# Input projections of a two-layer attention step run in bulk per head group, over more PSUM banks

## The chip, the cores and the metric

The kernel runs on all 8 cores of one Trainium2 chip (two dies of four cores). Each core takes two of the sixteen prompt sequences and one of the eight sample streams; nothing is exchanged. The metric is the device time in microseconds of the slowest core. PE is the matmul engine (its weight loads are PEld), DVE the vector, ACT the scalar and POOL the general engine, SP the one that issues most DMAs. Each engine works through its own queue in program order.

## What is computed

Two layers over `x_prompt` (16 x 2048 x 1024) and over `x_sample` (8 x 16 x 1024, each with a cache of 2048 keys and values):

```
h = rms_norm(x, norm_g)
q, k, v, gate = split(h @ w_in)                       # 1024 -> 4 x 1024
layer 0: q, k = rms_norm per 64 features; two softmax maps per head with ALiBi,
         chunk-causal; a = p1 - lam * p2; o = rms_norm(a @ v)
layer 1: stick-breaking: z = q.k/8; log_keep = log(1 - sigmoid(z));
         a = exp(log_sigmoid(z) + sum of log_keep over later keys); o = a @ v
x = x + (o * silu(gate)) @ w_out                      # k and v are outputs too
```

## The kernel before

`Prog` records every operation with the slots (buffers) it reads and writes, keeps one list per engine in the order of the calls, and sets semaphore waits from the slots. So the order of the calls is the order in each engine's queue, and one slot per PSUM bank (`PS[0]` to `PS[7]`, 512 floats wide) means that a bank's next writer waits for its last reader.

For each sequence and layer `phase_a` normalizes x and writes its transpose `hT`. Then come eight groups (`NG = 8`) of 128 features: one head of layer 0, two heads of layer 1. A group has three parts.

*Input projection*, `in_proj_tasks`: a list of small pieces for each step of 512 tokens (4 steps in a prompt). `mm_proj` (line 425) is eight accumulating 512-column matmuls of `w_in` with `hT`, once each for q, k and gate, all into bank 6. Layer 0: `norm_a` squares on ACT (446) and averages on PE (448) into bank 7, `norm_b` and `norm_c` are Ln and Exp on ACT (452, 456), `q0_c` writes the normalized q to `qpad` (DVE, 462), `k0_c1` the normalized k to a buffer (DVE, 468), `k0_c` casts it on POOL and transposes it on PE (478) into bank 7, `k0_d` copies that out for the k output. The gate takes three ACT operations (430, 434, 438) and a multiplication on DVE (442). `v0_mm` (510) is 32 matmuls of 128 columns into bank 7, `v0_evac` copies them out. Layer 1: `q1_b` (500) and `k1_b` (505) evacuate q and k on DVE, and `kv1_mm` (537) computes k and v by token, two tiles at a time, 16 matmuls of 256 columns into bank 6, which `kv1_evac` (544) copies out.

*Attention*, `attn0` or `attn1`: 72 steps in 8 blocks of 256 queries, as a software pipeline of 3 or 5 stages (`run_pipeline`). Layer 0: scores (702) in banks 0 and 1, exponentials (723), output (735) in banks 2 and 3, sums (738) in bank 4; at a block's end `epilogue` evacuates (763, 772) and puts pieces in `fg`. Layer 1: scores (848) in banks 0 to 2, two ACT operations (863, 865), suffix sums (875), the carry of all columns (879) into bank 3 (`CB`), two DVE additions (882, 890), exponential (904), output (914) in bank 4 or 5.

*Output projection*, `out_proj_member` (624, 627): two matmuls per 128 queries into one bank (5 or 7), each added to x on DVE before the next. A group ends with `flush_fg`, so PE goes through the last of these with a DVE addition between each two.

In the main loop the projection of group 0 is run by itself. That of group g+1 is put in the queue `bg`, and `run_pipeline` takes pieces of it, evenly spread over the ticks of group g's attention. q, k, v and gate of a group are double buffered by the parity of `widx`, as are the weights `wi`; `load_w(widx + 2)` issues the weight loads of the group after next on POOL's queue. In the sample stage `in_proj_tasks` also loads the V cache (POOL) and transposes the K cache in four chunks (415, 418) that pass through the three `stg` buffers (loads on SP's queue).

Of the kernel before, what the change touches and what calls it, by code (L numbers as in the profile page):

```python
# [10 lines left out]
ALU = mybir.AluOpType  # L11
# [10 lines left out]
NEGBIG = -30000.0  # L22
OPT_SUMO = False
# [174 lines left out]
def build_program():  # L198
# [27 lines left out]
    with ExitStack() as es:  # L226
# [164 lines left out]
        def in_proj_tasks(seq, layer, g, widx):  # L391
# [6 lines left out]
            AUX = 7 if layer == 0 else 6  # L398
# [6 lines left out]
            if seq.sample:  # L405
# [4 lines left out]
                def cache_chunk(c4):  # L410
                    sidx = next_stg()
                    P.dma("sp", stg[sidx][:, :].rearrange("p (a b) -> p a b", b=128),
                          ckv[:, c4 * 4:c4 * 4 + 4, g * 128:(g + 1) * 128], writes=[STG[sidx]])
                    for i4 in range(4):
                        P.op("pe", lambda e, i4=i4: e.transpose(
                            ps[AUX][:, i4 * 128:(i4 + 1) * 128], stg[sidx][:, i4 * 128:(i4 + 1) * 128], identf[:, :]),
                            reads=[STG[sidx], CONST], writes=[PS[AUX]])
                    P.op("dve", lambda e: e.tensor_copy(out=kTs[:, c4 * 512:(c4 + 1) * 512], in_=ps[AUX][:, :]),
                         reads=[PS[AUX]], writes=[KT[st_]])
# [25 lines left out]
            def norm_a(nt, sqi, PJ):  # L445
                P.op("act", lambda e: e.activation(out=w16[sqi][:, :nt], in_=ps[PJ][:, :nt], func=AF.Square),
                     reads=[PS[PJ]], writes=[W16[sqi]])
                P.op("pe", lambda e: e.matmul(ps[AUX][:, :nt], c16[:, C_BO:C_BO + 128], w16[sqi][:, :nt],
                                              start=True, stop=True), reads=[W16[sqi], CONST], writes=[PS[AUX]])

            def norm_b(nt):
                P.op("act", lambda e: e.activation(out=w32[IL][:, :nt], in_=ps[AUX][:, :nt], func=AF.Ln, bias=EPS),
                     reads=[PS[AUX]], writes=[W32[IL]])

            def norm_c(nt):
                P.op("act", lambda e: e.activation(out=w32[IR][:, :nt], in_=w32[IL][:, :nt], func=AF.Exp, scale=-0.5),
                     reads=[W32[IL]], writes=[W32[IR]])

            def q0_c(t0, nt, PJ):
                for c in range(2):  # L460
# [3 lines left out]
                        in1=w32[IR][r0:r1, :nt], op0=ALU.mult, op1=ALU.mult),  # L464
                        reads=[PS[PJ], SC, W32[IR]], writes=[QP[st_]])

            def k0_c1(t0, nt, PJ):
                P.op("dve", lambda e: e.scalar_tensor_tensor(
                    out=w32[IK][:, :nt], in0=ps[PJ][:, :nt], scalar=sc[:, GK:GK + 1], in1=w32[IR][:, :nt],
                    op0=ALU.mult, op1=ALU.mult), reads=[PS[PJ], SC, W32[IR]], writes=[W32[IK]])  # L470

            def k0_c(t0, nt, tk):
# [4 lines left out]
                for i4 in range(ntile):  # L477
                    P.op("pe", lambda e, i4=i4: e.transpose(
                        ps[AUX][:p_, i4 * 128:(i4 + 1) * 128], w32[IK][:, i4 * 128:i4 * 128 + p_], identf[:, :]),
                        reads=[W32[IK], CONST], writes=[PS[AUX]])  # L480

            def k0_d(t0, nt):
# [3 lines left out]
                P.op("dve", lambda e: e.tensor_copy(out=stg[si_][:p_, :ntile * 128], in_=ps[AUX][:p_, :ntile * 128]),  # L486
                     reads=[PS[AUX]], writes=[STG[si_]])
# [528 lines left out]
```

How the kernel before makes its waits and increments, by code:

```python
            def body(eng, items=items, e=e):  # L183
                for waits, fn in items:
                    for key, val in waits:
                        eng.wait_ge(self._semof(key), val)
                    if fn is None:
                        continue
                    if isinstance(fn, tuple):
                        _, out, in_, slot = fn
                        eng.dma_start(out=out, in_=in_).then_inc(slot.dma_sem, 16)
                    else:
                        fn(eng).then_inc(self.sem[e], 1)
```

## Time and profile before

| | us |
|---|---|
| median of 3 runs | 6871.57 (6809.54 to 6893.54) |
| the profiled execution | 6844.43 |
| its span on the slowest core | 6842.9 |
| PE busy | 4384.8 (64%) |
| PE weight loads | 2366.0 (35%) |
| ACT busy | 3649.4 (53%) |
| DVE busy | 3180.0 (46%) |
| POOL busy | 317.3 (5%) |

The stages of the profiled core, from the starts of the score matmuls: first sequence layer 0 groups 203.7 to 1550.2, layer 1 1731.9 to 3143.6; second sequence 3341.4 to 4708.4 and 4889.1 to 6338.8; sample stream from 6376.7 to the end. Between two stages lie the end of the last group, `phase_a` and group 0's projection. "Busy" counts an instruction from start to end; matmuls overlap one another, so a batch is read from its start to its end. A bracket at the end of a timeline row is the idle time of that engine ahead of it and what ended it. The granted clock is that of PE as a share of 2.4 GHz; 0.5 is 1.2 GHz.

### The profile page before, as it was taken

The page shows a single profiled execution, that of the slowest core. Times are in us where ns is not written, and L with a number is a line of the kernel's source. Part 1 is how long each engine was busy: PE and PEld are TensorE (multiplying, and loading weights), DVE is VectorE, ACT ScalarE, POOL GpSimd, SP SyncE. Part 2 cuts the span into 40 slices and gives each one's busy share as a digit, 9 for nine tenths or more (in the row PEclk, how much of TensorE's full clock was granted, in tenths as well). Part 3 has the DMA queues.
Part 4 walks back from the last instruction along what each step waited for, and adds up shares of the span by engine and source line. Part 5 has one row for each costly group of instructions (what it writes and reads, how often), then busy time and mean ns, then how long its engine had stood idle before and what let it go on. Part 6 is the DMA issues. An engine that isn't in the chain of part 4 may idle for free.

```text
span 6842.9 us, 88976 instructions; the slowest of 8 cores (6777.7 to 6842.9 us)
## 1 busy us (share of the span) xinstructions
PE 4384.8 (64%) x25384; PEld 2366.0 (35%) x25384; DVE 3180.0 (46%) x5364; ACT 3649.4 (53%) x7028; POOL 317.3 (5%) x536
## 2 busy tenths in 40 slices
PE   3666666664777777764566666664677777776445
PEld 2333333342333333322333333443333333332233
DVE  2333333332676666674233333333466666666223
ACT  2444444452677676775344444444366677767223
POOL 0000000000000000000000000000000000000010
PEclk9888888886999899996788888777887899878555
DMA  3100000000111001011100000000100000002554
GB/s 80 24 21 21 19 21 21 21 16 7 24 21 21 18 21 21 19 47 71 25 21 19 21 21 21 19 22 1 24 21 19 19 21 21 12 19 57 97 93 79
DMA packets 273076, 199.10 MB, mean 29 GB/s; under 512 B 43584, under 2 KB 257344, under 8 KB 272608
## 3 DMA queue, kind: packets, MB, share of 16 engines
q0 software_dynamic: 89856, 71.31, 7.3%
q1 hardware_dynamic: 182752, 122.11, 6.0%
q8 instruction: 226, 3.70, 0.2%
q14 instruction: 242, 1.98, 0.1%
HBM read 180.46 MB, written 84.21 MB: 39 GB/s over the span
## 4 chain that ended last, share of the span: by engine, by line
PE 50%; DVE 21%; ACT 14%; issue 11%; DMA 3%; DVEq 1%; POOL 0%; ACTq 0%; SPq 0%; POOLq 0%
PE ps L425 13%; DVE sb_x_sb L627 6%; PE ps L624 5%; PE ps L537 4%; PE ps L735 4%; PE ps L738 3%; PE ps L702 3%; PE ps L875 3%; DVE sb_w32all L890 3%; PE ps L914 3%; PE ps L879 2%; DVE sb_w32all L882 2%; DMA sb_stg<-ck 2%; PE ps L848 2%; ACT sb_w32all L863 2%
## 5 line engine op out<-in xcount | busy, mean ns | idle before, releaser
L627 DVE TENSOR_TENSOR sb_x_sb<-ps,sb_x_sb 128x512 f32<-128x512 f32 (+1 forms) x1056 | 727.1, 689 | 802.6 <-PE ps L624 630.0
L425 PE MATMUL ps<-sb_hT,sb_wi 128*128 128x512 bf16 (+1 forms) x3456 | 972.6, 416 | 159.5 <-DVE sb_qpad L500 68.5
L904 ACT ACTIVATE sb_w<-sb_w32all 128x512 bf16<-128x512 f32 (+1 forms) x1152 | 670.5, 582 | 690.7 <-DVE sb_w32all L882 605.7
L723 ACT ACTIVATE sb_w<-ps,sb_cf 128x512 bf16<-128x512 f32 (+2 forms) x1152 | 702.9, 617 | 574.1 <-PE ps L702 442.5
L624 PE MATMUL ps<-sb_wo,sb_w 128*128 128x512 bf16 (+1 forms) x1056 | 464.8, 440 | 816.5 <-DVE sb_x_sb L627 667.8
L882 DVE TENSOR_TENSOR sb_w32all<-ps,sb_w32all 128x512 f32<-128x512 f32 (+1 forms) x1152 | 729.3, 633 | 481.6 <-PE ps L875 212.9
L865 ACT ACTIVATE sb_w<-sb_w32all 128x512 bf16<-128x512 f32 (+1 forms) x1288 | 758.4, 589 | 120.8 <-ACT sb_w32all L863 3.5
L863 ACT ACTIVATE sb_w32all<-ps 128x512 f32<-128x512 f32 (+1 forms) x1288 | 694.4, 539 | 174.3 <-PE ps L853 148.0
L875 PE MATMUL ps<-sb_w,sb_c 128*128 128x512 bf16 (+1 forms) x1288 | 496.6, 386 | 229.8 <-ACT sb_w L865 218.8
L890 DVE TENSOR_TENSOR sb_w32all<-ps,sb_w32all 128x512 f32<-128x512 f32 (+1 forms) x1016 | 631.4, 621 | 2.3 <-PE ps L914 0.6
L735 PE MATMUL ps<-sb_w,sb_Vb 128*128 128x256 bf16 (+2 forms) x2312 | 513.7, 299 | 91.2 <-ACT sb_w L723 83.3
L702 PE MATMUL ps<-sb_qpad,sb_kT 128*128 128x128 bf16 (+2 forms) x4624 | 543.5, 236 | 0.0
L425 PEld LDWEIGHTS ps<-sb_hT,sb_wi 128*128 128x128 bf16 x3456 | 337.9, 110 | 542.8 <-issue 394.9
L914 PE MATMUL ps<-sb_w,sb_Vb 128*128 128x512 bf16 (+1 forms) x1288 | 496.5, 386 | 41.7 <-ACT sb_w L904 39.9
L848 PE MATMUL ps<-sb_qpad,sb_kT 128*128 128x256 bf16 (+2 forms) x2576 | 507.8, 280 | 8.6 <-ACT sb_w L901 7.4
L738 PE MATMUL ps<-sb_w,sb_c 128*128 128x512 bf16 (+1 forms) x1288 | 507.2, 394 | 0.0
L879 PE MATMUL ps<-sb_w,sb_c 128*128 128x512 bf16 (+1 forms) x1152 | 442.4, 384 | 75.1 <-DVE sb_w32all L890 67.9
L624 PEld LDWEIGHTS ps<-sb_wo,sb_w 128*128 128x128 bf16 (+1 forms) x1056 | 105.7, 100 | 1095.9 <-issue 1088.9
L702 PEld LDWEIGHTS ps<-sb_qpad,sb_kT 128*128 128x128 bf16 (+1 forms) x4624 | 419.6, 109 | 182.4 <-issue 76.4
L848 PEld LDWEIGHTS ps<-sb_qpad,sb_kT 128*128 128x128 bf16 (+1 forms) x2576 | 253.1, 104 | 271.9 <-issue 149.7
L789 PE MATMUL ps<-sb_w,sb_c 128*128 128x256 bf16 (+1 forms) x136 | 43.4, 319 | 465.5 <-ACT sb_w L787 418.4
L537 PE MATMUL ps<-sb_wi,sb_hT 128*128 128x256 bf16 (+1 forms) x2112 | 314.2, 300 | 37.2 <-DVE sb_gT L442 28.4
(78 smaller groups left out, 4784.9 us busy)
## 6 DMA issues: line engine op xcount, KB each, us to landing
sb_wi<-win POOLq DMA_DIRECT2D x48, 1024.0 KB, 9.4
sb_x_sb<-xp SPq DMA_DIRECT2D x32, 512.0 KB, 16.6
k0p<-sb_stg SPq DMA_DIRECT2D x64, 256.0 KB, 2.3
v0p<-sb_stg SPq DMA_DIRECT2D x64, 256.0 KB, 2.3
k1p<-sb_stg SPq DMA_DIRECT2D x128, 128.0 KB, 1.9
v1p<-sb_stg SPq DMA_DIRECT2D x128, 128.0 KB, 1.9
yp<-sb_x_sb SPq DMA_DIRECT2D x32, 512.0 KB, 2.6
sb_stg<-ck SPq DMA_DIRECT2D x64, 256.0 KB, 5.7
```

The costliest lines, as they stand in the source:

```text
L425: P.op("pe", lambda e, kc=kc: e.matmul(ps[PJ][:, :nt], wb[:, kc, col0:col0 + 128], hT[:, kc, t0:t0 + nt], start=(kc == 0), stop=(kc == 7)) ...
L624: P.op("pe", lambda e, half=half: e.matmul(ps[yb][:nq, :], w16[otile][:, c0:c0 + nq], wo[widx % 3][:, half * 512:(half + 1) * 512], start= ...
L627: P.op("dve", lambda e, half=half: e.tensor_tensor(out=x_sb[:nq, tq, half * 512:(half + 1) * 512], in0=ps[yb][:nq, :], in1=x_sb[:nq, tq, h ...
L702: P.op("pe", lambda e, col=col, kt=kt, c=c, qc=qc: e.matmul(ps[sbk][:pk, col:col + nq_], kTs[:, kt * 128:kt * 128 + pk], qp[c][:, qc], sta ...
L723: P.op("act", lambda e: e.activation(out=w16[eb][:pk, r0:r1], in_=ps[sbk][:pk, r0:r1], func=AF.Exp, bias=st["bias"][:pk, :]), reads=[PS[sb ...
L735: P.op("pe", lambda e, kt=kt, m=m, ob=ob: e.matmul(ps[ob][:, 0:2 * nq_], Vs[:pk, kt, :], w16[eb][:pk, m * 2 * nq_:(m + 1) * 2 * nq_], star ...
L738: P.op("pe", lambda e: e.matmul(ps[4][:, r0:r1], c16[:pk, C_ONE:C_ONE + 128], w16[eb][:pk, r0:r1], start=st["sfirst"], stop=st["slast"]), ...
L848: P.op("pe", lambda e, h=h: e.matmul(ps[ab][:pk, h * nqt:(h + 1) * nqt], kTs[:, kt * 128:kt * 128 + pk], qp[h][:, q0:q0 + nqt], start=(h = ...
L863: P.op("act", lambda e: e.activation(out=w32[eb][:pk, :n2], in_=ps[ab][:pk, :n2], func=AF.Exp), reads=[PS[ab]], writes=[W32[eb]])
L865: P.op("act", lambda e: e.activation(out=w16[spb][:pk, :n2], in_=w32[eb][:pk, :n2], func=AF.Ln, bias=1.0), reads=[W32[eb]], writes=[W16[spb]])
L882: P.op("dve", lambda e: e.tensor_tensor(out=w32[tb][:pk, :n2], in0=ps[ab][:pk, :n2], in1=w32[ra][:pk, :n2], op=ALU.add), reads=[PS[ab], W3 ...
L890: P.op("dve", lambda e: e.tensor_tensor(out=w32[rb][:, :n2], in0=ps[CB][:, :n2], in1=w32[ra][:, :n2], op=ALU.add), reads=[PS[CB], W32[ra]] ...
```

## The change

All pieces of a group's input projection are run at once, ahead of that group's own attention; `bg` stays empty. Within a step of 512 tokens all matmuls come first (q, k, gate, v or k/v by token), then the ACT and DVE work. q, k and gate rotate over banks 0 to 3; layer 0's mean squares use banks 4 and 5 in turn, its transposes bank 6, its v bank 7; layer 1's token pairs use banks 4 and 5. The norm of q and that of k have a buffer each (`IL`, `IR`). In attention, layer 0's output banks alternate between (2, 3) and (6, 7) from block to block, and layer 1's carry between banks 3 and 6 from step to step. The sample stage's cache transposes alternate between banks 6 and 7.

```diff
@@ cache_chunk
+                    tb_ = 6 + c4 % 2
-                            ps[AUX][:, i4 * 128:(i4 + 1) * 128], stg[sidx][:, i4 * 128:(i4 + 1) * 128], identf[:, :]),
+                            ps[tb_][:, i4 * 128:(i4 + 1) * 128], stg[sidx][:, i4 * 128:(i4 + 1) * 128], identf[:, :]),
@@ in_proj_tasks
-            AUX = 7 if layer == 0 else 6
+            AUX = 7
+            TRB = 6
+            msb = [4, 5]
...
-            pjs = [4, 6] if (layer == 0 and OPT_SUMO) else [6]
+            pjs = [0, 1, 2, 3]
...
+                pq, pk_, pg = next_pj(), next_pj(), next_pj()
+                A(mm_proj, t0, nt, 0, pq, 0, 8)
+                A(mm_proj, t0, nt, 128, pk_, 0, 8)
+                A(mm_proj, t0, nt, 384, pg, 0, 8)
                 if layer == 0:
...
+                    for i4 in range(ntile):
+                        A(v0_mm, t0, i4, p_)
+                    mq, mk = next_ms(), next_ms()
+                    A(norm_a, nt, ISQ[0], pq, mq)
+                    A(norm_a, nt, ISQ[1], pk_, mk)
+                    A(gate_a, t0, nt, pg)
+                    A(norm_b, nt, mq, IL)
+                    A(norm_c, nt, IL)
+                    A(norm_b, nt, mk, IR)
+                    A(norm_c, nt, IR)
+                    A(v0_evac, t0, nt)
+                    A(q0_c, t0, nt, pq, IL)
+                    A(k0_c1, t0, nt, pk_, IR)
+                    A(gate_c, t0, nt, pg)
                     A(k0_c, t0, nt, tk)
                     A(k0_d, t0, nt)
                 else:
...
+                    kbs = []
                     for i2 in range(0, ntile, 2):
                         n2 = min(2, ntile - i2)
+                        kb = 4 + (i2 // 2) % 2
                         for j in range(n2):
+                            A(kv1_mm, t0, i2 + j, j, p_, kb)
+                        kbs.append((i2, n2, kb))
+                    A(gate_a, t0, nt, pg)
+                    A(q1_b, t0, nt, pq)
+                    A(k1_b, t0, nt, tk, pk_)
+                    for (i2, n2, kb) in kbs:
+                        A(kv1_evac, t0, i2, n2, p_, kb)
+                    A(gate_c, t0, nt, pg)
@@ attn0
-                        ob = 2 + m
+                        ob = st["blk"]["ob"][m]
@@ attn1, s3
-            CB = 3
+                CB = (3, 6)[i % 2]
@@ the main loop
-                for t in in_proj_tasks(seq, layer, 0, widx):
-                    t()
                 for g in range(NG):
+                    for t in in_proj_tasks(seq, layer, g, widx):
+                        t()
                     load_w(widx + 2)
-                    if g + 1 < NG:
-                        bg.extend(in_proj_tasks(seq, layer, g + 1, widx + 1))
```

`gate_a` now holds the three ACT operations that were `gate_a`, `gate_b1` and `gate_b2`.

## Rows read from the trace of the kernel before

**Rows 1.** The page: its head, and the chain that ended last by engine.
```profile
span 6842.9 us, 88976 instructions; the slowest of 8 cores (6777.7 to 6842.9 us)
...
PE 50%; DVE 21%; ACT 14%; issue 11%; DMA 3%; DVEq 1%; POOL 0%; ACTq 0%; SPq 0%; POOLq 0%
```

**Rows 2.** Windows (stretch, its us, engines' busy us, clock, DMA): mixed groups and lone ones.
```profile
203.70:1431.60 1227.90, 793.00 (x5603) 483.43 (x5601) 408.57 (x673) 574.83 (x1036) 82.65 (x128) 0.84 0.10 21
1431.60:1550.20 118.60, 74.14 (x543) 48.99 (x541) 37.33 (x64) 60.44 (x106) 5.22 (x8) 0.84 0.05 8
1731.90:2999.10 1267.20, 911.31 (x4370) 420.14 (x4368) 866.54 (x1400) 898.17 (x1596) 33.91 (x72) 0.91 0.10 21
2999.10:3143.60 144.50, 90.69 (x389) 36.11 (x388) 103.40 (x167) 115.83 (x210) 0.55 (x1) 0.93 0.14 53
3341.40:4589.80 1248.40, 818.19 (x5604) 495.30 (x5602) 408.89 (x673) 575.33 (x1037) 82.67 (x128) 0.81 0.10 21
...
4889.10:6193.30 1304.20, 968.52 (x4371) 438.33 (x4369) 865.95 (x1400) 902.42 (x1596) 33.91 (x72) 0.84 0.10 20
```

**Rows 3.** Windows of group 0's separate projections: the first one, and all four.
```profile
118.00:203.70 85.70, 50.33 (x249) 23.95 (x250) 15.77 (x23) 22.04 (x36) 4.29 (x7) 0.78 0.07 22
...
sum 332.50, PE 198.47 PEld 96.44 DVE 63.16 ACT 58.39 POOL 14.18; mean PE 49.62 PEld 24.11 DVE 15.79 ACT 14.60 POOL 3.55
```

**Rows 4.** Score matmuls by line: durations, first to last start; mixed and lone group.
```profile
L702 PE MATMUL ps<-sb_qpad,sb_kT x272: 217/219/314, 1256.2 to 1418.3; 128*128 128x128 bf16 x136
...
L702 PE MATMUL ps<-sb_qpad,sb_kT x272: 217/219/314, 1431.6 to 1550.2; 128*128 128x128 bf16 x136
...
L848 PE MATMUL ps<-sb_qpad,sb_kT x144: 269/272/421, 2817.5 to 2987.3; 128*128 128x256 bf16 x144
...
L848 PE MATMUL ps<-sb_qpad,sb_kT x144: 269/271/421, 2999.1 to 3143.6; 128*128 128x256 bf16 x144
```

**Rows 5.** Timeline (start, length, engine, line) of group 0's projection in layer 1.
```profile
1656.60 3.57 PE L425 MATMUL ps<-sb_hT,sb_wi 128*128 128x512 bf16 x8 [1.74 <-DVE sb_qpad L500]
...
1661.12 1.89 PE L425 MATMUL ps<-sb_hT,sb_wi 128*128 128x512 bf16 x8 [0.94 <-DVE sb_kT L505]
1663.21 0.60 ACT L430 ACTIVATE sb_w32all<-ps 128x512 f32<-128x512 f32 x1 [13.14 <-PE ps L425]
...
1666.30 2.84 PE L537 MATMUL ps<-sb_wi,sb_hT 128*128 128x256 bf16 x16 [3.29 <-DVE sb_gT L442]
```

**Rows 6.** Timeline of group 0's projection in layer 0.
```profile
122.12 0.38 PE L448 MATMUL ps<-sb_w,sb_c 128*128 128x512 bf16 x1 [0.84 <-ACT sb_w L446]
122.65 0.60 ACT L452 ACTIVATE sb_w32all<-ps 128x512 f32<-128x512 f32 x1 [0.67 <-PE ps L448]
...
124.14 1.60 DVE L462 SCALAR_TENSOR_TENSOR sb_qpad<-ps,sb_sc,sb_w32all 64x512 bf16<-64x512 f32 x2 [6.39 <-ACT sb_w32all L456]
...
132.51 0.75 DVE L468 SCALAR_TENSOR_TENSOR sb_w32all<-ps,sb_sc,sb_w32all 128x512 f32<-128x512 f32 x1 [6.77 <-ACT sb_w32all L456]
...
133.51 1.09 PE L478 MATMUL ps<-sb_cf,sb_w32all 128*128 128x128 f32 x4 [2.63 <-DVE sb_w32all L468]
...
134.39 1.06 PE L425 MATMUL ps<-sb_hT,sb_wi 128*128 128x512 bf16 x2
```

**Rows 7.** What PE waited for ahead of line 879, 2999.1 to 3143.6 (us, times).
```profile
  DVE sb_w32all L890: 5.5, 6
```

**Rows 8.** Window of a stretch of layer 1 in the second sequence.
```profile
5145.00:5199.00 54.00, 41.27 (x186) 18.96 (x187) 36.78 (x60) 41.14 (x74) 0.80 (x2) 0.81 0.04 11
```

**Rows 9.** Timeline of a layer-0 sample group, and the window of the last one's attention.
```profile
6464.06 1.09 PE L415 MATMUL ps<-sb_cf,sb_stg 128*128 128x128 f32 x4
...
6475.12 1.09 PE L415 MATMUL ps<-sb_cf,sb_stg 128*128 128x128 f32 x4 [5.74 <-DMA sb_stg<-ck]
...
6484.60 0.18 PE L702 MATMUL ps<-sb_qpad,sb_kT 128*16 128x16 bf16 x1
...
6574.90:6582.10 7.20, 3.97 (x65) 3.10 (x64) 0.68 (x1) 4.28 (x16) 0.55 (x1) 0.50 1.13 249
```

More of the change, by code:

```diff
@@ L22 @@
 NEGBIG = -30000.0
+OPT_PJ2 = False
 OPT_SUMO = False
@@ L443, in gate_c, with norm_a, norm_b, norm_c @@
                                                       op=ALU.mult), reads=[PS[PJ], W32[IREC]], writes=[GT[st_]])
-            def norm_a(nt, sqi, PJ):
+            def norm_a(nt, sqi, PJ, MS):
                 P.op("act", lambda e: e.activation(out=w16[sqi][:, :nt], in_=ps[PJ][:, :nt], func=AF.Square),
                      reads=[PS[PJ]], writes=[W16[sqi]])
[L448 to L459, printed above, removed]
+                P.op("pe", lambda e: e.matmul(ps[MS][:, :nt], c16[:, C_BO:C_BO + 128], w16[sqi][:, :nt],
+                                              start=True, stop=True), reads=[W16[sqi], CONST], writes=[PS[MS]])
+            def norm_b(nt, MS, il):
+                P.op("act", lambda e: e.activation(out=w32[il][:, :nt], in_=ps[MS][:, :nt], func=AF.Ln, bias=EPS),
+                     reads=[PS[MS]], writes=[W32[il]])
+            def norm_c(nt, il):
+                P.op("act", lambda e: e.activation(out=w32[il][:, :nt], in_=w32[il][:, :nt], func=AF.Exp, scale=-0.5),
+                     reads=[W32[il]], writes=[W32[il]])
+            def q0_c(t0, nt, PJ, ir):
                 for c in range(2):
@@ L485, in k0_d @@
                 si_ = next_stg()
-                P.op("dve", lambda e: e.tensor_copy(out=stg[si_][:p_, :ntile * 128], in_=ps[AUX][:p_, :ntile * 128]),
-                     reads=[PS[AUX]], writes=[STG[si_]])
+                P.op("dve", lambda e: e.tensor_copy(out=stg[si_][:p_, :ntile * 128], in_=ps[TRB][:p_, :ntile * 128]),
+                     reads=[PS[TRB]], writes=[STG[si_]])
                 if seq.sample:
@@ L567, in next_pj, with next_ms @@
                 return b
+            def next_ms():
+                b = msb[nms[0] % 2]
+                nms[0] += 1
+                return b
             def A(f, *a):
                 tasks.append(lambda: f(*a))
-            for t0 in range(0, T, 512):
+            for bi_, t0 in enumerate(range(0, T, 512)):
                 nt = min(512, T - t0)
@@ L661, in attn0 @@
                 for a in range(0, 16, 2):
[L662 removed]
+                    blk = dict(q0=a * 128, members=[(a, 0, 128), (a + 1, 128, 128)], nq=128, nm=2,
+                               ob=[(2, 3), (6, 7)][(a // 2) % 2])
                     for d in range(0, a + 2):
```

76 lines of the change are left out of this document (19 added, 57 removed).

## Prediction

> **What bounds the kernel now.** I read the page first. The chain that ended last is half PE, a fifth DVE, a seventh ACT [rows 1]: no engine is simply full, and the answer must come from stages. Next the busy time by stretch. A prompt layer has eight groups. In groups 0 to 6 the attention of group g runs with the projection of group g+1 mixed in; group 7 has nothing to mix in. So the trace of before already holds both halves of the new kernel: attention alone (group 7) and a projection alone (group 0's, ahead of the attention). In layer 0 seven mixed groups take 1227.9 us, 175.4 each, and in layer 1 1267.2, 181.0 each [rows 2].
>
> Then I dated the groups by their score matmuls (272 in a layer-0 group, 144 in a layer-1 group) [rows 4]. A mixed layer-0 group runs from its first to its last score matmul in 162.1 us and 13.3 later the next one starts (1418.3 to 1431.6: last stages, epilogue, output projection). The lone group takes 118.6. In layer 1 it is 169.8 with a gap of 11.8, against 144.5 alone. The reader is to see that a mixed projection costs much less than a separate one: group 0's separate projections take 85.7 us for layer 0 and 332.5 for all four [rows 3], because each matmul batch there waits until its one bank has been evacuated.
>
> **The change, part by part.**
>
> *Removed, the mixing.* If attention alone takes what group 7 takes, and the gap stays (the flush at the end of a group is the same code), the seven groups of each prompt layer give back what they hold over 118.6 + 13.3 = 131.9 or 144.5 + 11.8 = 156.3. Layer 0: 1227.9 + 1248.4 - 14 x 131.9 = 629.7, or 45.0 a group. Layer 1: 1267.2 + 1304.2 - 14 x 156.3 = 383.2, or 27.4 a group [rows 2, 4]. The four separate projections of group 0 go as well: 332.5 [rows 3]. Together 1345.4 us leave.
>
> *Added, 16 bulk projections of layer 1.* Eight warm 512-column matmuls take 1.89 us and one takes 0.38, so they follow each other every (1.89 - 0.38)/7 = 0.216 us; cold it is 3.57 for eight [rows 5, 6]. A step of 512 tokens is 24 matmuls of 512 columns (q, k, gate) and 32 of 256 (k and v by token), as 40 of 512: 8.64 us. DVE needs two 0.69-us evacuations, q in two, k and the gate, all under 5 us, and ACT three of 0.6: both lie under PE now that q, k and gate rotate over banks 0 to 3 and the k/v pairs over 4 and 5. Nothing in the step makes PE wait. Four steps: 34.6. PE enters cold, since the output projection before it is four matmuls with a DVE add between each; one cold batch costs 3.57 - 1.89 = 1.7, two cost 3.4; I take 2.5, and 0.3 for the last evacuation. That is 37.4. The upper end is a projection that runs wholly at the granted clock of 0.81 that this core shows in a stretch of layer 1 [rows 8]: 34.6/0.81 + 2.5 = 45. The core was so in part of two stages, so I take 39.
>
> *Added, 16 bulk projections of layer 0.* PE work of a step is q, k, gate (24 of 512 columns), v (32 of 128, as 8) and two mean-square matmuls: 34 x 0.216 = 7.3 us. But this step ends in a wait. The k transposes need the normalized k, and they stand in PE's queue ahead of the next step's first matmul. I lay it out from the start of a step. Gate matmuls end at 5.35. ACT takes them 0.2 later (1663.01 to 1663.21) and does three gate operations at 0.70 each [rows 5]: 7.65. Then Ln, Exp for q and Ln, Exp for k, 0.60 to 0.63 each [rows 6]: 10.2. DVE does q in two (1.60) from 9.1 to 10.7, then k (0.7): 11.4. The transposes start 0.2 later at 11.6 and hold PE 0.88 until the next batch may go (133.51 to 134.39) [rows 6]: a step lasts 12.4 warm, with PE idle for 4.2 of it. In group 0's projections idle times of 3.3 us (1663.01 to 1666.30) go with a granted clock of 0.78 on average [rows 3, 5], so I expect one cold spell a step; at one cold batch it costs 1.7, at two 3.4, and I take 1.9: 14.3, four steps 57 us. Bounds: no cold spell but the first, 51; two cold batches each, 63.
>
> *Bank 6 beside 3 for the carry matmul (line 879).* In the lone layer-1 group PE waits for the carry's reader 5.5 us in six places [rows 7], near output projections. ACT, busy for 115.8 of the 144.5 us [rows 2], mostly goes on meanwhile. Bounds 0 and 5.5 a group; I take 2, nearer nothing: -32 over 16 groups.
>
> *Output banks (2,3)/(6,7) in layer 0.* A new block's first output matmul waits for ACT's exponentials, and after the epilogue's mean square for ACT again; the evacuation of the old banks is done by then, and the bank of the sums (4) still is one. 0.
>
> *Weights and caches.* The load of group g+2's weights is still issued when group g's projection has been read, now ahead of a whole attention: hidden. On SP's queue the three first cache chunks are still fetched under the previous attention; the fourth reuses the first's buffer. In a sample group of layer 0 PE waits 5.7 us for it, until 6475.1, 11.1 after the first transposes; from then to the last scores it is 9.5 [rows 9]. After the change the wait stays, four steps of attention that ran ahead of it do not, and behind it come a chain of some 5 us (transposes, projections, norms; an estimate from the 0.2 to 0.3-us operations there) and the 7.2 of attention alone [rows 9]: 12.2, so +3 a group. On POOL's queue the V cache of the next group now follows this group's epilogue instead of preceding its attention; it has the chunk wait to land. If the fourth chunk comes 5 us sooner, since fewer loads are beside it, the sign turns. 14 groups: +42 or -28, and I take +25.
>
> **Sum.** 16 x (57 + 39) = 1536, less 1345.4: +191; -32; +25: +184. On the span of 6842.9 this is 7027. That execution took 6844.4, and the median of the three runs is 27 above it: 7055 us, 2.7% slower. With all low ends it is 16 x 88.4 - 1345 - 88 - 28 = -47, with all high ones 16 x 108 - 1345 + 42 = +425.
>
> **The rivals.**
>
> *A. About as fast.* The cold spells in layer 0 are short and the carry bank gives most of its 5.5. 16 x (51 + 38) - 1345 = +79, less 70, plus 25: +34, 6905 us. For it: the interleaved kernel also pays for its clock (0.84 and 0.81 in the mixed layer-0 stretches [rows 2]), and bursts of matmuls may be granted more. Against it: the 4.2 us of idle PE in each step. Chance 0.29.
>
> *B. Slower by more: dense projections lower the clock.* Every layer-1 projection at 0.81 (45) and layer 0 with two cold batches (63): 16 x 108 - 1345 - 32 + 25 = +376, 7248. For it: this core did fall to 0.81 in a busy stretch [rows 8]. Against it: the first layer-1 stage, with PE busy for 911 of 1267 us, kept a mean of 0.91 [rows 2]. Chance 0.1. The Trainium skill (TensorE: Matmul & The Clock Gate, The HAM clock gate) has a chip-wide current limit that holds a die near this value once three of its cores run dense matmuls; the row of 0.81 agrees in size, and by that rule this rival would be the likeliest.
>
> *C. Faster, the other side.* The projection runs at PE's own pace in both layers because the rotated banks let every evacuation overlap: layer 0 at 4 x (7.3 + 0.9) = 33, layer 1 at 35. 16 x 68 - 1345 = -257, 6610. It decides below a pair of 1345 - 137 = 1208/16 = 75.5 us (with my +25 and -32 set aside). For it: in group 0 the single bank is what PE waits for [rows 5]. Against it: the banks do nothing about the transposes, which wait for a chain of ACT and DVE, not for a bank. Chance 0.07. The Trainium skill (Perfetto Trace Analysis, Optimizing Tensor Performance) asks for just this: independent matmul groups should rotate through banks so that evacuation overlaps the next group. By that rule alone C would be the forecast; the trace agrees that a single bank stalls a separate projection, yet not that the mixed one does.
>
> *D. The forecast,* separate projections with one stall a step in layer 0: 0.54.
>
> **How the numbers follow.** The forecast's own range is +120 to +260, 6990 to 7130. The range for 8 in 10 cuts C and the far ends of A and B: 6930 to 7210. About 2% (137 us) is what a measurement here tells from no change. Faster by more: C, 0.07. Within: A and the lower edge of D, 0.31. Slower by more: most of D and B, 0.62.
>
> **What the changed profile would show.** Groups of 190 us in layer 0 (118.6 + 13.3 + 57) and 195 in layer 1, with score matmuls from first to last in about 118.6 and 143 in every group. In layer 0's projections four idle times of PE of some 4 us, released by DVE's normalized k, and none such in layer 1's. Granted clock of 0.7 to 0.85 in layer 0's projections, near 1 in layer 1's after the first microseconds. No wait of the carry matmul for DVE. I am wrong if attention alone is not what group 7 shows, if the transposes' wait is short or hidden, or if layer 1's projections take far from 39 us.

## The result: 0.8% slower, not 2.7%

| | before | changed |
|---|---|---|
| median of all runs, us | 6849.8 (42 runs) | 6945.6 (41 runs) |
| ratio, changed over before | | 1.0081, 95% interval 1.0054 to 1.0107 |
| profiled execution, core 0, us | 6786.8 | 6842.9 |

The forecast was 7055 (2.7% slower), with a range from 6930. A change of 0.8% is some 55 us. In many runs of both kernels one die shows a lower granted clock and takes some per cent longer (in the profiled one of the changed kernel 1.6%), so the ratio leaves such runs out, and I read core 0 of the other die, in both kernels. Spans and granted clocks by die, first before, then changed:

```profile
die 0 (median of its cores): 6790.8 us, clock 0.832
die 1 (median of its cores): 6831.9 us, clock 0.815
```
```profile
die 0 (median of its cores): 6861.1 us, clock 0.852
die 1 (median of its cores): 6968.2 us, clock 0.803
```

Core 0 is 56 us longer than before, in line with the ratio, but it is the shortest core of its die in the changed kernel: cores 1 and 3 are 62 and 66 us longer than before, core 2 is 103. The surplus of core 2 lies in layer 0's groups (1442.3 and 1436.2 us for the two sequences, against core 0's 1419.0 and 1421.1). What follows is core 0's account, to some tens of us.

First the stages of core 0, cut at score matmuls: layer 0, layer 1, and the stretches between (end of the last group, `phase_a`, group 0's projection), and last the sample stage with the last prompt group's end. Windows, columns as in [rows 2]. Before:

```profile
199.30:1545.70 1346.40, 851.60 (x6033) 532.74 (x6142) 446.24 (x737) 634.59 (x1142) 88.10 (x136) 0.84 0.10 20
1545.70:1727.30 181.60, 82.00 (x360) 50.34 (x364) 52.71 (x64) 45.09 (x99) 3.48 (x8) 0.65 0.04 10
1727.30:3142.30 1415.00, 990.14 (x4666) 457.83 (x4757) 970.54 (x1567) 1013.86 (x1806) 34.59 (x73) 0.91 0.10 24
...
6279.80:6786.70 506.90, 227.56 (x2101) 159.16 (x2099) 140.52 (x503) 137.56 (x697) 45.76 (x75) 0.50 0.55 91
```
Changed:
```profile
168.90:1587.90 1419.00, 869.41 (x6034) 538.93 (x6142) 449.41 (x736) 654.60 (x1142) 88.31 (x135) 0.84 0.09 19
1587.90:1725.00 137.10, 69.87 (x360) 48.28 (x364) 51.73 (x63) 44.74 (x99) 3.48 (x8) 0.64 0.04 12
1725.00:3209.10 1484.10, 970.39 (x4667) 458.24 (x4757) 982.40 (x1567) 1004.42 (x1805) 34.59 (x73) 0.94 0.10 23
...
6411.50:6842.80 431.30, 242.91 (x2102) 169.10 (x2099) 142.51 (x503) 140.09 (x697) 45.73 (x75) 0.52 0.66 107
```

The stretch to the first score matmul is 30 us shorter, layer 0's eight groups 73 longer, the stretch to layer 1 44 shorter, layer 1's 69 longer. Over both sequences the four group stretches grow by 283 us and the four stretches ahead of them shrink by 152: the prompts cost +132. Then the last row: 506.9 became 431.3. The sample stage gives back 76, and +56 is left. My sum had +159 for the prompts and +25 for the sample stage. So of the 128 us that I was off, 27 lie in the prompts and 101 in the sample stage.

Inside a prompt group the plan held in the main. Score matmuls of one layer-0 and one layer-1 group, which answer to the lone groups of [rows 4] (118.7 and 143.5 us from first to last):

```profile
L701 PE MATMUL ps<-sb_qpad,sb_kT x272: 216/219/314, 353.7 to 472.4; 128*128 128x128 bf16 x136
...
L845 PE MATMUL ps<-sb_qpad,sb_kT x144: 269/272/421, 1916.0 to 2059.5; 128*128 128x256 bf16 x144
```

All 32 groups look like this: 116 to 122 us in layer 0, 142 to 144 in layer 1. A projection takes 53.6 to 56.9 us (forecast 57) and 36.1 to 37.7 (forecast 39). The step of layer 0, timeline of the second group's projection:

```profile
311.94 0.63 PE L479 MATMUL ps<-sb_cf,sb_w32all 128*128 128x128 f32 x4 [3.84 <-DVE sb_w32all L469]
...
312.40 7.03 PE L430 MATMUL ps<-sb_hT,sb_wi 128*128 128x512 bf16 x24
...
323.23 1.60 DVE L463 SCALAR_TENSOR_TENSOR sb_qpad<-ps,sb_sc,sb_w32all 64x512 bf16<-64x512 f32 x2 [1.14 <-ACT sb_w32all L457]
...
324.86 0.75 DVE L469 SCALAR_TENSOR_TENSOR sb_w32all<-ps,sb_sc,sb_w32all 128x512 f32<-128x512 f32 x1
...
325.76 0.63 PE L479 MATMUL ps<-sb_cf,sb_w32all 128*128 128x128 f32 x4 [4.11 <-DVE sb_w32all L469]
...
326.22 7.03 PE L430 MATMUL ps<-sb_hT,sb_wi 128*128 128x512 bf16 x24
```

Line 479 holds the k transposes, 469 the normalized k. The chain that I laid out is there: q in two (1.60), k, 0.15 later the transposes, and PE idle for 3.8 to 4.2 us ahead of them (I had 4.2). From one batch to the next it is 13.8. The 24 matmuls behind the wait took 7.03 us in 34 of the 48 steps that have a step ahead of them, 6.5 to 6.65 in seven and 7.39 in one; in six they took 5.34, the time at the full clock, after the same wait:

```profile
526.46 0.63 PE L479 MATMUL ps<-sb_cf,sb_w32all 128*128 128x128 f32 x4 [3.84 <-DVE sb_w32all L469]
526.92 5.34 PE L430 MATMUL ps<-sb_hT,sb_wi 128*128 128x512 bf16 x24
```

Six us from the start of such a batch have a granted clock of 0.72 at 312.40 and of 1.00 at 526.90. What PE waited for, over the whole of core 0 of the changed kernel (us in total, times, longest):

```profile
PE ps L873 <- ACT sb_w L862: 578.0, 814, 1.8
...
PE ps L479 <- DVE sb_w32all L469: 247.3, 64, 4.2
...
PE ps L420 <- DMA sb_stg<-ck: 28.0, 14, 3.4
```
and before, where 415 is the line of the cache transposes and 879 that of the carry:
```profile
PE ps L415 <- DMA sb_stg<-ck: 107.6, 30, 7.3
...
PE ps L879 <- DVE sb_w32all L890: 70.1, 99, 1.3
```

All 64 steps of the layer-0 prompt projections wait for k, 247 us together. The wait for cache chunks fell from 107.6 to 28.0, by about what the sample stage gained (experiments 3 and 8 test it). Nobody waits for the carry's bank any more, and yet, as the experiments show, nothing came of it.

### The profile page after: what moved, and what is told of

Read it like the earlier page. It is cut to its first block, busy times and chain, and to the rows that moved or that the text cites. A ratio compares the mean times of both kernels' runs of the same rounds, so it can differ in the third digit from the quotient of the medians.

```text
span 6979.0 us, 89733 instructions; the slowest of 8 cores (6842.9 to 6979.0 us)
## 1 busy us (share of the span) xinstructions
PE 4411.0 (63%) x24966; PEld 2439.3 (35%) x25384; DVE 3212.2 (46%) x5364; ACT 3672.2 (53%) x7028; POOL 319.9 (5%) x536
## 4 chain that ended last, share of the span: by engine, by line
PE 44%; ACT 25%; DVE 16%; issue 11%; DMA 1%; ACTq 1%; DVEq 0%; another core or an unknown queue 0%; POOL 0%; SPq 0%; POOLq 0%
PE ps L430 12%; DVE sb_x_sb L625 7%; ACT sb_w32all L860 6%; PE ps L622 6%; ACT sb_w L902 5%; PE ps L734 5%; ACT sb_w L862 5%; PE ps L701 4%; PE ps L538 4%; PE ps L737 3%; PE ps L873 2%; ACT sb_w L722 2%; DVE sb_w32all L880 2%; PE ps L374 2%; PE ps L845 1%
## 5 line engine op out<-in xcount | busy, mean ns | idle before, releaser
L430 PE MATMUL ps<-sb_hT,sb_wi 128*128 128x512 bf16 (+1 forms) x3390 | 847.8, 413 | 11.7 <-DVE sb_hT L383 5.6
L873 PE MATMUL ps<-sb_w,sb_c 128*128 128x512 bf16 (+1 forms) x1288 | 494.4, 384 | 560.5 <-ACT sb_w L862 545.4
L860 ACT ACTIVATE sb_w32all<-ps 128x512 f32<-128x512 f32 (+1 forms) x1288 | 692.3, 538 | 38.0 <-PE ps L845 33.2
L734 PE MATMUL ps<-sb_w,sb_Vb 128*128 128x256 bf16 (+2 forms) x2312 | 558.4, 322 | 111.7 <-ACT sb_w L722 76.6
L701 PE MATMUL ps<-sb_qpad,sb_kT 128*128 128x128 bf16 (+2 forms) x4624 | 589.1, 251 | 16.2 <-issue 7.7
L701 PEld LDWEIGHTS ps<-sb_qpad,sb_kT 128*128 128x128 bf16 (+1 forms) x4624 | 456.3, 118 | 213.9 <-issue 137.5
L430 PEld LDWEIGHTS ps<-sb_hT,sb_wi 128*128 128x128 bf16 x3456 | 356.6, 111 | 469.2 <-issue 283.5
L737 PE MATMUL ps<-sb_w,sb_c 128*128 128x512 bf16 (+2 forms) x1176 | 502.0, 428 | 0.0
L912 PE MATMUL ps<-sb_w,sb_Vb 128*128 128x512 bf16 (+1 forms) x1192 | 462.3, 388 | 53.5 <-ACT sb_w L902 47.6
L435 ACT ACTIVATE sb_w32all<-ps 128x512 f32<-128x512 f32 (+1 forms) x144 | 79.4, 552 | 721.8 <-PE ps L538 418.7
L877 PE MATMUL ps<-sb_w,sb_c 128*128 128x512 bf16 (+2 forms) x1136 | 440.0, 387 | 0.0
L873 PEld LDWEIGHTS ps<-sb_w,sb_c 128*128 128x128 bf16 x1288 | 128.1, 99 | 882.0 <-issue 865.3
L447 ACT ACTIVATE sb_w<-ps 128x512 bf16<-128x512 f32 (+1 forms) x144 | 79.4, 551 | 598.9 <-PE ps L430 598.2
```

What stands on the lines that cost most here:

```text
L430: P.op("pe", lambda e, kc=kc: e.matmul(ps[PJ][:, :nt], wb[:, kc, col0:col0 + 128], hT[:, kc, t0:t0 + nt], start=(kc == 0), stop=(kc == 7)) ...
L701: P.op("pe", lambda e, col=col, kt=kt, c=c, qc=qc: e.matmul(ps[sbk][:pk, col:col + nq_], kTs[:, kt * 128:kt * 128 + pk], qp[c][:, qc], sta ...
L734: P.op("pe", lambda e, kt=kt, m=m, ob=ob: e.matmul(ps[ob][:, 0:2 * nq_], Vs[:pk, kt, :], w16[eb][:pk, m * 2 * nq_:(m + 1) * 2 * nq_], star ...
L737: P.op("pe", lambda e: e.matmul(ps[4][:, r0:r1], c16[:pk, C_ONE:C_ONE + 128], w16[eb][:pk, r0:r1], start=st["sfirst"], stop=st["slast"]), ...
L860: P.op("act", lambda e: e.activation(out=w32[eb][:pk, :n2], in_=ps[ab][:pk, :n2], func=AF.Exp), reads=[PS[ab]], writes=[W32[eb]])
L873: P.op("pe", lambda e: e.matmul(ps[ab][:pk, :n2], c16[:pk, C_NT:C_NT + pk], w16[spb][:pk, :n2], start=False, stop=True, skip_group_check=T ...
```

## Experiments

Times of experiments are compared by ratios to the kernel before, and stages by core 0 of each profiled execution. Line numbers move by a few lines from kernel to kernel.

### 1. The k transposes one step later

```diff
+                    if late:
+                        A(k0_c, *late[0])
+                        A(k0_d, *late.pop(0)[:2])
...
-                    A(k0_c, t0, nt, tk)
-                    A(k0_d, t0, nt)
+                    A(k0_cast, t0, nt, tk)
+                    late.append((t0, nt, tk))
...
+            if late:
+                A(k0_c, *late[0])
+                A(k0_d, *late.pop(0)[:2])
```
The late pieces stand behind the next step's matmuls and ahead of its mean squares; those of the last step stand at the end of the projection. POOL's cast of k (`k0_cast`) stays where it was.

> The changed kernel, but the four k transposes of a step in layer 0 (and the copy behind them) are issued after the next step's matmuls; nothing is left out. Theory (the one stall of a step is PE waiting for the normalized k, about 4 us of the 13.8 that a step takes): three of four stalls go, a layer-0 projection falls from 55 us to 38 to 44, the whole by 170 to 270 us, to about 0.97 of the kernel before. Rival (the length is set by the clock, which falls and rises anyway, or by ACT's nine operations): projection above 50 us, less than 80 us in all.

Ratio 0.9775 (0.9679 to 0.9871); core 0 took 6673.0, 170 less than in the changed kernel (188 by the medians of the die, 6861.1 and 6672.7). PE in a layer-0 projection (line 481 is the transposes, 513 v), and its two waits there over the whole kernel:

```profile
303.34 3.61 PE L430 MATMUL ps<-sb_hT,sb_wi 128*128 128x512 bf16 x16 [1.32 <-DVE sb_qpad L463]
306.79 1.95 PE L513 MATMUL ps<-sb_wi,sb_hT 128*128 128x128 bf16 x32
308.58 0.61 PE L481 MATMUL ps<-sb_cf,sb_w32all 128*128 128x128 f32 x4
...
309.45 1.89 PE L430 MATMUL ps<-sb_hT,sb_wi 128*128 128x512 bf16 x8
312.94 3.61 PE L430 MATMUL ps<-sb_hT,sb_wi 128*128 128x512 bf16 x16 [1.60 <-DVE sb_qpad L463]
```
```profile
PE ps L430 <- DVE sb_qpad L463: 64.7, 48, 1.7
PE ps L481 <- DVE sb_w32all L469: 61.7, 16, 4.1
```

In three of four steps the transposes wait for nothing; the 16 waits left are those of the last step of each projection, which has no next one. A step is 9.6 us, and a layer-0 projection 43.1 instead of 55. Sixteen times 12 is 192 us, of which some 20 are lost again in attention groups about 1 us longer. Two things went: the idle time, and the cold matmuls behind it, for the first eight of a step now take 1.89 in all 48 cases. A wait of 1.3 to 1.7 us remains: the second accumulation of a step finds its bank still read by q's normalizing pass. The stall of 4 us in these steps is thus the cost of the order of pieces, not of the bulk form.

### 2. Attention's banks as before

```diff
-                               ob=[(2, 3), (6, 7)][(a // 2) % 2])
+                               ob=(2, 3))
...
-                CB = (3, 6)[i % 2]
+                CB = 3
```

> The changed kernel with the attention banks of before: the carry always in bank 3, the outputs of layer 0 always in banks 2 and 3. Theory (the carry bank is worth the difference between 144.5 and 143 us of attention, the output banks nothing): slower than the changed kernel by 20 to 30 us. Rival (all waits of the carry matmul, 5.5 us a group, lay on the path): by 80 to 90 us. Layer 0's attention stays at 118 us in both.

Core 0 took 6865.0 in its profiled execution against 6842.9, but the medians of the die are 6863.3 and 6861.1, and layer 1 is no longer: the eight groups of each sequence take 1484.5 and 1481.2 us, against 1484.1 and 1481.5. Waits of PE in this kernel (877 is the carry):

```profile
PE ps L873 <- ACT sb_w L862: 501.3, 872, 1.1
...
PE ps L877 <- DVE sb_w32all L888: 86.6, 111, 1.3
```

With one carry bank PE waits 86.6 us for it. With two it waits nothing there, and 76.7 more one line earlier, for ACT (501.3 to 578.0). The wait was covered: PE, without it, arrives sooner at an exponential that is not done. The theory of 20 to 30 us fell with its cause, although core 0's 22 us would fit its number. They lie in layer 0's two stages (1432.3 and 1436.0 against 1419.1 and 1421.1), where the carry bank is not used. Nor do they show an effect of the output banks: the cores of the same die show 1419 to 1442 us for these stages in the changed kernel and 1422 to 1439 here, and core 0 in experiment 6, which has the changed banks, 1432.2 and 1425.7.

### 3. Prompts mixed as before, sample stage as changed

The main loop takes the old interleaved pieces in prompts and the bulk ones in the sample stage:
```diff
+                CB = (3, 6)[i % 2] if seq.sample else 3
...
+                mixed = (not seq.sample) and layer in (0, 1)
+                    if mixed and g + 1 < NG:
+                        bg.extend(in_proj_mixed(seq, layer, g + 1, widx + 1))
```

> The prompts as before (projections mixed into the attention, the banks of before), the sample stage as in the changed kernel. Theory (the sample stage became shorter by itself, since the cache chunks are fetched while attention runs): 60 to 85 us faster than before, ratio about 0.99. Rival (the stage looked shorter because the cores came to it at another time): no difference from before.

Ratio 0.9856 (0.9797 to 0.9915); core 0 took 6718.9, 68 less than before. From the first score matmul of the sample stage to the end core 0 takes 396.1 us, against 469.2 before and 398.3 in the changed kernel. The gain of the sample stage, 73 us, comes alone and whole.

### 4. Unmixed only: old order of pieces, old banks

```diff
-                for t in in_proj_tasks(seq, layer, 0, widx):
-                    t()
                 for g in range(NG):
+                    for t in in_proj_tasks(seq, layer, g, widx):
+                        t()
                     load_w(widx + 2)
-                    if g + 1 < NG:
-                        bg.extend(in_proj_tasks(seq, layer, g + 1, widx + 1))
```

> The kernel before, with each group's projection run ahead of its own attention and nothing else changed: one bank for q, k and gate, one for the rest. Theory (the new banks and order are what makes a separate projection affordable): every projection takes the 80 to 86 us of group 0's, attention 118 and 144: 16 x 166 - 1345 = +1300 us or so, about 8150 us. Rival (the order of the work within a step matters little once it is separate): under +400 us.

8128 us in its one run, where the shortest run of the kernel before beside it took 6832: 19% slower. Projections take 85.4 to 87.3 us in layer 0 and 74.8 to 84.9 in layer 1, as group 0's did [rows 3]. So the four rotating banks and the matmuls issued first are together worth some 31 us a layer-0 group and 41 a layer-1 group; without them the bulk form is ruinous. No run parts the two. The Trainium skill (Perfetto Trace Analysis, Optimizing Tensor Performance) advises to rotate independent matmul groups through banks. This experiment is in line with it (85 us with one bank, 55 rotating, the order changed as well). Experiment 2 shows a case where a second bank brought nothing: 86.6 us of waits for the one bank went, and no time.

### 5. Group ends taken between the next projection's pieces

On top of experiment 1, the last output projection of a prompt group is issued piece by piece between those of the next projection:
```diff
@@ run_pipeline
-            flush_fg()
-            while bg:
-                bg.popleft()()
@@ the main loop
-                    for t in in_proj_tasks(seq, layer, g, widx):
+                    for ti, t in enumerate(in_proj_tasks(seq, layer, g, widx)):
                         t()
+                        if fg and ti >= 1 and not seq.sample:
+                            fg.popleft()()
+                    flush_fg()
```
In the sample stage of this kernel the mean square of a group's last output (bank 5) is overwritten by the next projection's before it is read, so part of the sample result is wrong; the prompts compute the same.

> e1_k_later, and in the prompts the pieces that end a group (mean square, output projection) are no longer flushed before the next group's projection, but taken one by one between its pieces from the second piece on. Theory (the 12.9 and 11.7 us between a group's last score matmul and the next projection are mostly waits of PE for DVE and ACT, which other matmuls can fill): 28 boundaries shorter by 5 to 9 us, 140 to 250 us faster than e1, near 0.95 of the kernel before. Rival (PE goes in order, so the waits only move in among the projection's matmuls): less than 60 us faster than e1.

Ratio 0.9727 (0.9666 to 0.9788); core 0 took 6602.6, 70 less than in experiment 1, between theory and rival. In layer 0 the time from the last score to the next projection falls from 12.9 to some 5, but the projection grows from 43.1 to some 47, since each DVE addition now stands between PE's batches:

```profile
285.96 0.38 PE L631 MATMUL ps<-sb_wo,sb_w 128*128 128x512 bf16 x1
287.28 0.38 PE L631 MATMUL ps<-sb_wo,sb_w 128*128 128x512 bf16 x1 [0.95 <-DVE sb_x_sb L634]
...
290.00 0.38 PE L631 MATMUL ps<-sb_wo,sb_w 128*128 128x512 bf16 x1 [1.89 <-DVE sb_x_sb L634]
```

From one group's scores to the next it is 52.3 instead of 56.0 in layer 0, 46.6 instead of 48.2 in layer 1. In layer 0 about half of what was moved is still waited for, in another place. In layer 1 nothing is gained: the attention of a group is 1.4 us longer (144.5 against 143.1), and its stages take 1482.2 and 1481.8 against 1481.1 and 1485.6.

### 6. Four staging buffers

```diff
-        NST = 3
+        NST = 4
```

> The changed kernel with four staging buffers in place of three, so that the fourth cache chunk does not wait for the first's transposes. Theory (PE's remaining wait of some 3 us for it in a sample group is all that is left of the loads): 15 groups shorter by 3 us, 35 to 50 us faster than the changed kernel. Rival (the V cache or the memory rate is late next): under 15 us.

Ratio 1.0034 (0.9991 to 1.0076), against 1.0081 of the changed kernel; the medians of die 0 are 6818.6 and 6861.1, 43 us apart. The sample stage from its first score matmul takes 361.8 instead of 398.3, and the wait of the cache transposes for DMA is gone:

```profile
PE ps L420 <- DMA sb_stg<-ck: 0.9, 3, 0.4
```

### 7. Experiment 1, with layer-1 prompt groups 1 to 7 mixed as before

> e1_k_later, but in the prompts' layer 1 groups 1 to 7 are projected inside the attention of the group before, as in the kernel before (carry bank 3 there). Theory (layer 1's attention leaves PE idle while ACT works, so that a mixed projection costs 25 us where a separate one costs 36.5): 14 groups shorter by about 11 us, 130 to 160 us faster than e1, about 0.957 of before. Rival (with the banks spread, mixed and separate cost the same): within 40 us of e1.

The edit takes `mixed` of experiment 3 for layer 1 only, with group 0 in bulk, and carry bank 3 in prompts. Ratio 0.9583 (0.9507 to 0.9659). Windows of the two layers of the first sequence, in experiment 1 and here:

```profile
156.20:1502.10 1345.90, 866.53 (x6143) 537.24 (x6142) 447.44 (x736) 654.22 (x1142) 88.04 (x135) 0.85 0.10 20
1639.20:3120.30 1481.10, 991.61 (x4758) 458.98 (x4757) 981.64 (x1567) 1005.49 (x1806) 34.43 (x73) 0.94 0.10 23
```
```profile
155.70:1495.40 1339.70, 843.76 (x6034) 535.47 (x6142) 447.42 (x736) 654.57 (x1142) 88.13 (x135) 0.85 0.10 20
1632.60:3038.70 1406.10, 975.55 (x4666) 453.68 (x4756) 970.18 (x1568) 1012.87 (x1806) 34.47 (x73) 0.92 0.11 24
```

Layer 1 is 75 us shorter when mixed (78 in the second sequence). Its attention has holes for the matmuls: PE waits 220.6 us for ACT ahead of the suffix sums, against 541.7 in experiment 1. In layer 0 it is nearly even: 1345.9 in bulk with the late transposes against 1346.4 mixed before, and 1346.3 against 1362.8 in the second sequence; beside that the bulk form makes the separate projection of group 0 shorter. A mixed layer 0 with late transposes was not run.

### 8. Cache chunks only after the group before

The reading that the sample stage gains by earlier loads, turned round: each chunk's load also waits for the last output addition of the group before.
```diff
-                          ckv[:, c4 * 4:c4 * 4 + 4, g * 128:(g + 1) * 128], writes=[STG[sidx]])
+                          ckv[:, c4 * 4:c4 * 4 + 4, g * 128:(g + 1) * 128], reads=[X[0]], writes=[STG[sidx]])
```

> The changed kernel, but each load of a cache chunk also waits for the last output projection of the group before, so that no chunk is fetched while attention runs. Theory (the sample stage gained because three chunks are fetched during attention): sample groups grow from 25 to 30 us or more, the whole by 60 to 110 us over the changed kernel. Rival (it gained because the projection's chain is shorter in bulk, and the fetch is hidden or not is no matter): under 20 us.

Ratio 1.0186 (1.0104 to 1.0267); the sample stage takes 461.5, nearly the 469.2 of before, and PE waits 88.4 us for chunks, where it was 107.6 before and 28.0 in the changed kernel. SyncE's issues in the three kernels, one layer-0 sample group each (outputs of k and v, then four chunks; a row lasts from the first issue to the last): before, changed, and here.

```profile
6456.25 0.34 SPq L191 DMA_DIRECT2D k0s<-sb_stg  x1
6461.58 0.34 SPq L191 DMA_DIRECT2D v0s<-sb_stg  x1
6462.08 5.22 SPq L191 DMA_DIRECT2D sb_stg<-ck  x4
```
```profile
6519.95 0.34 SPq L192 DMA_DIRECT2D k0s<-sb_stg  x1
...
6520.79 14.08 SPq L192 DMA_DIRECT2D sb_stg<-ck  x4
```
```profile
6580.73 0.34 SPq L192 DMA_DIRECT2D k0s<-sb_stg  x1
6595.26 5.78 SPq L192 DMA_DIRECT2D sb_stg<-ck  x4
```

Before, the loads of the next group stand on SyncE's queue behind the v output of a projection that is spread over the whole attention, so they start where the group ends. In the changed kernel that output is written ahead of the attention, three chunks start at its beginning, and only the fourth, which needs a freed buffer, is late:

```profile
6533.30 3.18 PE L420 MATMUL ps<-sb_cf,sb_stg 128*128 128x128 f32 x12
6539.86 1.09 PE L420 MATMUL ps<-sb_cf,sb_stg 128*128 128x128 f32 x4 [3.38 <-DMA sb_stg<-ck]
```

The last chunk's transposes start 6.6 us after the first's, against 11.1 before [rows 9]; the distance from group to group is 25.2 us instead of 29.0 in layer 0, and 24.9 instead of 30.2 in layer 1. Here it is 29.7 and 29.1. The weight loads of a group are issued right behind the late chunks before (6463.63), but some 15 us ahead of them in this kernel (6580.41 against 6595.26): most of the wait comes back without them.

### 9. The norms first

On top of experiment 1, each step's mean squares come ahead of v's matmuls, the norms ahead of the gate on ACT, and on DVE the normalized q and k ahead of v's evacuation.
```diff
+                    mq, mk = next_ms(), next_ms()
+                    A(norm_a, nt, ISQ[0], pq, mq)
+                    A(norm_a, nt, ISQ[1], pk_, mk)
                     for i4 in range(ntile):
                         A(v0_mm, t0, i4, p_)
...
-                    A(gate_a, t0, nt, pg)
...
-                    A(v0_evac, t0, nt)
+                    A(gate_a, t0, nt, pg)
                     A(q0_c, t0, nt, pq, IL)
                     A(k0_c1, t0, nt, pk_, IR)
+                    A(v0_evac, t0, nt)
```

> e1_k_later with the mean squares of q, k and gate issued right after their own matmuls, ahead of those of v, and the norms ahead of the gate on ACT. Theory: in e1 each of the 256 steps of a layer-0 projection (16 groups) still lets PE wait 1.3 to 1.6 us for q's bank, which is read by the normalizing pass of q that starts only after the square root and reciprocal on ACT; issued earlier this wait goes, so layer-0's projection falls from 43 to 38 or 39 us, and the whole time by 60 to 75 us below e1 (about 0.967 of the kernel before). Rival: the wait moves to the next bank (v or gate) and under 20 us is gained (0.976).

(A correction: sixteen projections have 64 steps, not 256, and 48 of them have this wait; the 60 to 75 us were worked out from 4 to 5 us a projection.) Core 0 took 6614.2, 59 us below experiment 1. There is no ratio of this kernel; the shortest runs of the two are 6620 and 6677.

```profile
307.35 3.61 PE L430 MATMUL ps<-sb_hT,sb_wi 128*128 128x512 bf16 x16 [0.80 <-DVE sb_qpad L463]
```

The wait is halved, not gone: the projection takes 40.6 us instead of 43.1, where 38 to 39 was expected. That is some 40 us for sixteen. Of the rest, 11 lie in the layer-0 attention of the first sequence (942.9 for eight groups, against 953.9), nothing in that of the second (954.7 and 955.1), 4 in the sample stage; I can't name a cause, and attention groups vary by as much within a kernel.

### 10. All that paid, in one kernel

Experiment 7 with the norms first, the layer-0 group ends between pieces of the next projection (their output projections in bank 6, so that nothing is overwritten, and the attention's outputs in banks 2 and 3 only), and four staging buffers.

> All parts that had paid in single runs: bulk projections with the k transposes one step later and the norms first, layer-1 prompt groups 1 to 7 mixed as in the kernel before, the layer-0 group-end pieces (last output projection) taken between pieces of the next projection, four staging buffers for cache chunks. Theory: the gains stand in different stretches and add: e7's 6525 us, less 65 (norms), 50 (tail) and 40 (staging): 6370 to 6400, 0.935 of the kernel before. Rival: they don't add, since ACT or the granted clock sets the next bound: above 6450.

6409 us, ratio 0.937 (0.9332 to 0.9407), 6.3% faster than the kernel before and 7% faster than the change. Windows of layer 0, layer 1 and the sample stage from its first score:

```profile
151.40:1449.40 1298.00, 859.85 (x6142) 538.79 (x6142) 443.29 (x735) 650.05 (x1142) 86.28 (x135) 0.86 0.10 21
1587.40:2994.60 1407.20, 1002.74 (x4759) 455.86 (x4757) 970.91 (x1568) 1013.08 (x1806) 34.69 (x74) 0.91 0.11 24
...
6025.30:6391.40 366.10, 224.91 (x2029) 158.99 (x2029) 129.94 (x481) 132.23 (x676) 44.77 (x73) 0.56 0.75 118
```

Against experiment 7 layer 0 gives 42 and 49 us (115 expected for both), the sample stage 33 (40 expected), and layer 1 loses 1 and 10; with 8 us from the stretches between that is 121 of 155. The gains add, but come out smaller than forecast. The time is just above the forecast's 6400, and well off the rival's 6450.

## Why the prediction was off

**The step that failed is the sample stage, sign and all: +25 forecast, -76 measured.** I wrote that "the three first cache chunks are still fetched under the previous attention", and kept the wait of 11.1 us. On SyncE's queue of the kernel before they were not fetched there (experiment 8's first fence): they started with the group's end. The row on which it could be seen is the chunks' issue, 6462.08 there, 3.7 ahead of that group's first transposes at 6465.75. I had asked for PE's wait only. Experiment 8 puts the late start back and loses 63 of the 76 us (what the other 13 are is open); experiment 3 gets the gain without the rest of the change. I had named this sign ("if the fourth chunk comes 5 us sooner", -28), at 2 us a group, read from a layer-0 group for all 14; a group became 3.8 shorter there and 5.3 in layer 1, which I had not looked at.

**Layer 0's projection: right in mechanism, 57 forecast, 55 measured.** The stall of 4.2 was 3.8 to 4.2. I took the transposes to hold PE for 0.88, the row of a cold group [rows 6]; here it is 312.40 - 311.94 = 0.46. The cold spell cost 1.7 in most steps (24 matmuls take 7.03 where warm ones take 23 x 0.216 + 0.38 = 5.35), nothing in six of 48, and 1.4 on average, where I had 1.9. So the granted clock of a projection was higher than my 0.7 to 0.85: 0.87 in the one of 298.20 to 354.10. Experiment 1 shows that the stall was all that kept this from being a clear gain.

**Layer 1's projection: 39 forecast, 36.5 measured.** It runs at PE's own pace, as laid out, behind a cold entry that costs 1.3 to 1.9 us in most (I had 2.5). The 1.6 that I had added for a lower clock did not come on this die, where the projection of the second group shows 0.95:

```profile
1879.30:1916.00 36.70, 36.32 (x222) 22.46 (x226) 15.60 (x23) 7.43 (x12) 2.82 (x7) 0.95 0.16 44
```

Rival B's lower clock is not seen on this die. On the other one it is: core 5, with a mean of 0.80, takes 37.1 to 42.6 us for the layer-1 projections of its second sequence, and up to 60.1 in layer 0. So the lower clock of B exists, and decides nothing on core 0. Its cause is not shown, and dense projections alone do not bring it: the kernel before has a stretch at 0.81 too [rows 8], and in the profiled execution of experiment 1 all eight cores, from 1800 to 1825 us of their spans, are in a layer-1 projection with PE busy for 23.6 to 25.0 of the 25 us and a granted clock of 1.00. Together the two sizes are 16 x 96 - 16 x 91.5 = 72 us too much.

**The carry bank: -32 forecast, 0 measured.** The 5.5 us in [rows 7] were true waits, and covered ones (experiment 2). That the lone group took 144.5 and bulk groups take 142.3 to 143 must have another cause. The rows point to the clock, though no run tests it by itself. Its first 6 us ran at a granted clock of 0.50; the same stretch of a group that follows its own projection, in experiment 4, at 1.00. Windows of core 0, before and experiment 4:

```profile
2997.80:3003.80 6.00, 5.29 (x17) 2.08 (x15) 2.08 (x3) 4.10 (x8) 0.56 (x1) 0.50 0.25 44
```
```profile
3661.90:3667.90 6.00, 4.18 (x23) 1.83 (x21) 2.21 (x4) 4.95 (x9) 1.85 (x3) 1.00 0.54 81
```

**What the change removes: 1345 forecast, 1332 found, in part by luck.** With projections of 1464 and no gain by the carry, +132 in the prompts means that 1464 - 132 = 1332 us were given back on this core. But I had read the 1345 from core 5, of the other die, whose last layer-1 stage is 51 us longer than core 0's (1449.7 against 1398.3); the stretch of [rows 8] has a granted clock of 0.81 there and 1.00 on core 0. The same rule on core 0's rows of before gives 1288. So I had some 57 too much from a slower core, and 44 too little by the rule, since bulk groups are a little shorter than lone ones: 118 us against 118.5 and 122.3 in layer 0, 143 against 144.5 and 145.7 in layer 1. To within 2 us a group the lone group was a fair stand-in.

The tally: -72 (projections), +32 (carry), +13 (removed, a remainder and not a reading) and -101 (sample) are the 128 us between +184 and +56. Rival A's 6905 was nearest in size, but not by its own causes: it had warm steps and a gain by the carry bank, and neither came.

## What to carry to other kernels

Before a prefetch is called hidden, look at the row of its issue, not only at who waits for its data: on SyncE's queue here a load started only when the output ahead of it had, and an output that is spread over a stage held back the next stage's loads. When work is pulled together, whatever depends on a long chain through other engines should be issued one step late, so that PE meets it done; that alone was worth 170 us here. Take the mixing out only where the attention has no holes for it: once the transposes were late, layer 0 was even or a little better in bulk, and layer 1 lost 75 us a sequence; and a wait that another wait covers (the carry's bank, the group ends) is worth nothing or half.

## What the runs showed of the hardware

The price of an idle time of PE lies in the batch behind it too. After 3.8 to 4.2 us of idling the next 24 matmuls took 1.7 us longer in 34 of 48 steps of layer 0, 1.2 to 2.0 in eight, and nothing in six; the same wait of 3.84 us ended at a granted clock of 0.72 in one step and of 1.00 in another. After 1.3 to 1.7 us (experiment 1) sixteen took 3.61 in all 48 cases, the full pace (15 x 0.216 + 0.38). A step's wait of 4 us was thus mostly one of 5.7.

The place of a load mattered: four chunks of 256 KB a group, issued at the end of the group before, made PE wait up to 7.3 us at a time, 107.6 in all before and 88.4 in experiment 8. It was 28.0 when three of them were issued 12.5 us ahead of the first transposes (6520.79 to 6533.30) instead of 3.7.
